# Expert stage: gathers dealt out evenly over the groups, last group and final norm in token halves

### Which function is being tuned?

```python
gate = softmax(top_s)                                   # 16 experts for each of 8 heads
act = gelu(einsum('thkd,td->thk', u_experts[eid], h))   # 16384 experts of one neuron
y = x + einsum('thk,thkd->td', gate * act, v_experts[eid])
y = y * rsqrt(mean(y * y, -1) + EPS) * norm_final
```

### What does the change do?

- The 544 indirect DMAs of the gathers are one stream, and 20 of them are issued in each group; before, a group had one whole slot of 17, some groups two. There are four row buffers in place of three, and the sum of rows is kept in two halves.
- ScalarE takes all four high parts of the next coefficients after its weight cast for the third unit of the group; before, two came after the cast for the second unit and two after that for the third.
- The last group is done in two token halves (256 columns, then 256), its four units being loaded and split twice. The squares of a unit are taken one unit later. The first half's norm and half of its scalings lie within the second half's matmuls; results go to buffers of their own and are stored two tiles at a time.
- The norm after the stage is gone as a block of its own; its code is in the stage, and one Ln on a dummy value stands ahead of the last root.
- One semaphore is merged into another at the memory load.

The core of the diff:

```diff
     place = region(HR, H_SIZE)
     chi = [place(f"chi{i}", [GRP, TP], F32R) for i in (0, 1)]
     clo = [place(f"clo{i}", [GRP, TP], F32R) for i in (0, 1)]
-    rows = [place(f"rows{i}", [KT, P]) for i in range(3)]
-    row_sum = place("row_sum", [KT, P])
-    slots_of = lambda group: range(min(group + (group + 5) // 6, SLOTS), min(group + 1 + (group + 6) // 6, SLOTS)) if group >= 0 else ()
+    rows = [place(f"rows{i}", [KT, P]) for i in range(4)]
+    row_sum.append(place("row_sum1", [KT // 2, P]))
+    ROW_DMAS, PER_GROUP = KT + 1, 20
+    slots_of = lambda group: [j for j in range(SLOTS) if (ROW_DMAS * (j + 1) - 1) // PER_GROUP == group]
 
     def pool_rows(pool, group):
 
-        for j in slots_of(group):
-            s = j % 3
-            if j >= 3:
-                pool.wait_ge(row_used, j - 2)
-            nc.gpsimd.indirect_dma_start(slot_h[:, j:j + 1], None, h_s.rearrange("k p (t o) -> (k p t) o", o=1),
-                                         bass.IndirectOffsetOnAxis(ap=slot_at[:, j:j + 1], axis=0)).then_inc(row_loaded[s], 16)
-            for o in range(KT):
+        for piece in range(PER_GROUP * group, min(PER_GROUP * (group + 1), ROW_DMAS * SLOTS)):
+            j, o = piece // ROW_DMAS, piece % ROW_DMAS - 1
+            s = j % 4
+            if o < 0:
+                if j >= 4:
+                    pool.wait_ge(row_used, j - 3)
+                nc.gpsimd.indirect_dma_start(slot_h[:, j:j + 1], None, h_s.rearrange("k p (t o) -> (k p t) o", o=1),
+                                             bass.IndirectOffsetOnAxis(ap=slot_at[:, j:j + 1], axis=0)).then_inc(row_loaded[s], 16)
+            else:
                 nc.gpsimd.indirect_dma_start(rows[s][:, o], None, a["units"].rearrange("u p (t n) -> (u p t) n", n=P),
                                              bass.IndirectOffsetOnAxis(ap=slot_row[:, j:j + 1], axis=0),
                                              element_offset=o // 4 * (P * KT * P) + o % 4 * (GRP * P)).then_inc(row_loaded[s], 16)
 
     def dve_row(dve, j):
-        s = j % 3
-        dve.wait_ge(row_loaded[s], 16 * (KT + 1) * (j // 3 + 1))
+        s = j % 4
+        dve.wait_ge(row_loaded[s], 16 * ROW_DMAS * (j // 4 + 1))
         nc.vector.tensor_tensor(slot_h[:, j:j + 1], slot_h[:, j:j + 1], slot_gate[:, j:j + 1], ALU.mult).then_inc(slots_kept, 1)
         dve.wait_ge(slots_kept, j + 2)
-        if j == 0:
-            ins = nc.vector.tensor_scalar(row_sum[:], rows[s][:], slot_h[:, j:j + 1], None, ALU.mult)
-        else:
+        if j:
             dve.wait_ge(row_used, j)
-            ins = nc.vector.scalar_tensor_tensor(row_sum[:], rows[s][:], slot_h[:, j:j + 1], row_sum[:], ALU.mult, ALU.add)
+        for b, total in enumerate(row_sum):
+            part = rows[s][:, KT // 2 * b:KT // 2 * (b + 1)]
+            if j == 0:
+                ins = nc.vector.tensor_scalar(total[:], part, slot_h[:, j:j + 1], None, ALU.mult)
+            else:
+                ins = nc.vector.scalar_tensor_tensor(total[:], part, slot_h[:, j:j + 1], total[:], ALU.mult, ALU.add)
         ins.then_inc(row_used, 1)
 
     def pe_sample(pe):
         pe.wait_ge(row_used, SLOTS)
         for k in range(KT):
-            ins = nc.tensor.matmul(pm[:, 0, 1, k * TS:(k + 1) * TS], row_sum[:, k], consts[:, C_SEL:C_SEL + TS], start=True, stop=True)
+            ins = nc.tensor.matmul(pm[:, 0, 1, k * TS:(k + 1) * TS], row_sum[k // (KT // 2)][:, k % (KT // 2)], consts[:, C_SEL:C_SEL + TS], start=True, stop=True)
         ins.then_inc(sample_out, 1)
 
...
         for r in (0, 1):
             for w in range(VU):
                 m = VU * r + w
-                if not (last and m >= 2 * VU - 2):
-                    load_unit(sp, i * (2 * VU) + (V0 + m + 2), (V0 + m) % 2)
+                load_unit(sp, i * (2 * VU) + (V0 + m + 2), (V0 + m) % 2, UNITS - 3 * VU + m + 2 if last and m >= 2 * VU - 2 else None)
                 if (r, w) == (0, 0):
                     for s in (0, 1):
                         sp.wait_ge(h_stored[s], 8 * P + PRIME)
                 if w == 0 and not last:
                     sp.wait_ge(coef_ready, i * (2 * GRP) + GRP * (r + 1))
                     load_group(sp, i * 2 + (r + 2), r)
-
-    def pair_pe(pe, i):
+        if last:
+            for w in range(VU - 2):
+                load_unit(sp, UNITS + w + 2, (V0 + w) % 2, UNITS - VU + w + 2)
+
+    def unit_pe(pe, i, r, n, cols, first=False):
+        slot = (V0 + n) % 2
+        pe.wait_ge(lo_ready, i * (2 * VU) + (V0 + n + 1))
+
+        def operand_ready(k):
+            pe.wait_ge(clo_ready, i * (2 * GRP) + (GRP * r + k + 1))
+
+        for d in range(4):
+            if d % 2 == 0:
+                pe.wait_ge(psum_free, i * (2 * KT) + (V0 + 4 * n + d))
+            products([out_slot(d)[:, 0, cols]],
+                     [(whi[:, slot, GRP * d + k], wlo[:, slot, GRP * d + k], [(chi[r][:, k, cols], clo[r][:, k, cols])]) for k in range(GRP)],
+                     before=operand_ready if first and d == 0 else None).then_inc(tiles_done, 1)
+
+    def pair_pe(pe, i, last):
         for r in (0, 1):
             for w in range(VU):
-                n = VU * r + w
-                slot = (V0 + n) % 2
-                pe.wait_ge(lo_ready, i * (2 * VU) + (V0 + n + 1))
-
-                def operand_ready(k):
-                    pe.wait_ge(clo_ready, i * (2 * GRP) + (GRP * r + k + 1))
-
-                for d in range(4):
-                    if d % 2 == 0:
-                        pe.wait_ge(psum_free, i * (2 * KT) + (V0 + 4 * n + d))
-                    products([out_slot(d)[:, 0, 0:TP]],
-                             [(whi[:, slot, GRP * d + k], wlo[:, slot, GRP * d + k], [(chi[r][:, k], clo[r][:, k])]) for k in range(GRP)],
-                             before=operand_ready if (w, d) == (0, 0) else None).then_inc(tiles_done, 1)
+                unit_pe(pe, i, r, VU * r + w, PART[0] if last and r else slice(0, TP), w == 0)
+
+    END = NGRP // 2 - 1
+    PART = [slice(0, TP // 2), slice(TP // 2, TP)]
+    WIDTH = [slice(0, TP // 2), slice(TP // 2, T)]
+    FINAL_SUM = [pu[:, 0, 1, 0:TP // 2], pu[:, 1, 1, 0:T - TP // 2]]
+    FIRST_TOTAL = 5
+    place = region(HR + 4 * 4 * GRP * TP, H_SIZE - 4 * 4 * GRP * TP)
+    y_out = [place(f"y_out{b}", [KT, w.stop - w.start]) for b, w in enumerate(WIDTH)]
+
+    def ahead_act(act, i, n):
+        split_hi(act, (V0 + n + 1) % 2, i * VU + ((V0 + n + 1) // 2 + 1), i * (2 * KT) + (V0 + 4 * n))
+
+    def squares_of(act, b, tiles):
+        for o in tiles:
+            taken(act, END * (2 * KT) + (V0 + KT * (b + 1) + o))
+            act.wait_ge(squares_summed, KT * b + o - 2 + (squares_before + 1 + PRIME))
+            nc.scalar.activation(squares[:, o % 2, 0:WIDTH[b].stop - WIDTH[b].start], x[:, o, WIDTH[b]], ACT.Square).then_inc(squared, 1)
+
+    def root(act, b):
+        act.wait_ge(total_ready, FIRST_TOTAL + b)
+        nc.scalar.activation(rinv[:, WIDTH[b]], FINAL_SUM[b], ACT.Ln, scale=1.0 / D, bias=vecs[:, V_EPS:V_EPS + 1]).then_inc(scale_logged, 1)
+        act.wait_ge(scale_logged, FIRST_TOTAL + b)
+        nc.scalar.activation(rinv[:, WIDTH[b]], rinv[:, WIDTH[b]], ACT.Exp, scale=-0.5).then_inc(scale_ready, 1)
 
     def pair_act(act, i, last):
         for r in (0, 1):
             for w in range(VU):
                 n = VU * r + w
-                if not (last and n == 2 * VU - 1):
-                    split_hi(act, (V0 + n + 1) % 2, i * VU + ((V0 + n + 1) // 2 + 1), i * (2 * KT) + (V0 + 4 * n))
-                if w < 2 and not (last and r):
-                    for q in (2 * w, 2 * w + 1):
+                ahead_act(act, i, n)
+                if w == 1 and not (last and r):
+                    for q in range(GRP):
                         act_coef(act, i * 2 + (r + 1), 1 - r, q)
                 if last and r:
                     if w == 0:
                         act.wait_ge(sum_cleared, sums_before + 1)
-                    for o in range(4 * w, 4 * w + 4):
-                        taken(act, i * (2 * KT) + (V0 + KT + o))
-                        act_square(act, x, o, o % 2, T, squares_before)
+                    if w:
+                        squares_of(act, 0, range(4 * w - 4, 4 * w))
+
+    def add_tile(dve, i, n, d, cols):
+        o = 4 * (n % VU) + d
+        finished(dve, i * (2 * KT) + (V0 + 4 * n + d + 1))
+        nc.vector.tensor_tensor(x[:, o, cols], out_slot(d)[:, 0, cols], x[:, o, cols], ALU.add).then_inc(psum_free, 1)
+
+    def scaled_out(dve, b, tiles):
+        for k in tiles:
+            nc.vector.scalar_tensor_tensor(y_out[b][:, k], x[:, k, WIDTH[b]], vecs[:, V_FINAL + k:V_FINAL + k + 1],
+                                           rinv[:, WIDTH[b]], ALU.mult, ALU.mult).then_inc(scaled_ready, 1)
 
     def pair_dve(dve, i, last):
         for n in range(2 * VU):
@@ -1645,12 +1648,9 @@
                     dve_row(dve, j)
             if last and n == 1:
                 dve_sample(dve)
-            if not (last and n == 2 * VU - 1):
```

(69 more changed lines are left out.)

### What does the profiler show before the change?

How to read it: one execution, slowest core, us unless ns; L and a number is a source line. 1 busy time by engine, 2 the same in 40 slices (tenths; PEclk the granted TensorE clock), 3 DMA queues, 4 the chain that set the end, 5 groups by cost and what they waited for, 6 DMA issues and landing times. The chain is left out here.

```text
span 5077.7 us, 80029 instructions
## 1 busy us (share of the span) xinstructions
PE 4875.7 (96%) x32881; PEld 4548.1 (90%) x32881; DVE 2611.5 (51%) x3759; ACT 1229.4 (24%) x1251; POOL 1758.1 (35%) x1065
## 2 busy tenths in 40 slices
PE   8999999899989999999999999999898989989897
PEld 8999888899969999999999999999787777878786
DVE  4455556533222336676777777400565556556554
ACT  3233333223121313222211111122121222122122
POOL 0000000020001003333333333334767777777832
PEclk9999999999989999999999999999999999999998
DMA  3233433332342234332444444443444444544432
GB/s 151 90 139 116 158 106 95 107 120 83 136 144 91 94 108 166 117 116 105 137 139 140 148 131 154 147 174 126 149 163 162 157 157 162 173 141 171 149 140 84
DMA packets 247261, 678.84 MB, mean 134 GB/s; under 512 B 22896, under 2 KB 131824, under 8 KB 190320
## 3 DMA queue, kind: packets, MB, share of 16 engines
q1 hardware_dynamic: 229744, 643.75, 36.0%
q0 software_dynamic: 17408, 33.61, 2.4%
HBM read 568.81 MB, written 108.46 MB: 133 GB/s over the span
## 5 line engine op out<-in xcount | busy, mean ns | idle before, releaser
L241 PE MATMUL pu<-xhi,whi 128*128 128x272 f32 x7456 | 1547.8, 289 | 28.5 <-DVE xlo L507 12.4
L241 PE MATMUL pu<-xhi,wlo 128*128 128x272 f32 x7456 | 1545.5, 289 | 0.0
L241 PE MATMUL pu<-xlo,whi 128*128 128x272 f32 x7456 | 1540.0, 288 | 0.0
L241 PEld LDWEIGHTS pu<-xhi,whi 128*128 128x128 f32 x7456 | 1173.9, 189 | 31.8 <-issue 24.1
L241 PEld LDWEIGHTS pu<-xlo,whi 128*128 128x128 f32 x7456 | 1174.3, 189 | 0.0
L241 PEld LDWEIGHTS pu<-xhi,wlo 128*128 128x128 f32 x7456 | 1166.7, 189 | 0.0
L225 ACT CAST whi<-raw 128x2048 fp32r<-128x2048 f32 x393 | 748.6, 1905 | 1461.8 <-PE pm L241 1049.1
L230 POOL TENSOR_TENSOR wlo<-raw,whi 128x2048 fp32r<-128x2048 f32 x128 | 600.1, 4688 | 1208.7 <-ACT whi L225 1208.7
L230 DVE TENSOR_TENSOR wlo<-raw,whi 128x2048 fp32r<-128x2048 f32 x265 | 649.5, 2451 | 391.9 <-ACT whi L225 384.4
L1548 POOL DMA_INDIRECT rows<-units,gcum x512 | 570.3, 1114 | 156.0 <-issue 156.0
L241 PE MATMUL pu<-chi,whi 128*128 128x512 f32 x1024 | 407.5, 398 | 86.4 <-DVE x L1653 84.5
(11 more groups left out here) (319 smaller groups left out, 4890.8 us busy)
## 6 DMA issues: line engine op xcount, KB each, us to landing
raw<-units SPq DMA_DIRECT2D x393, 1024.0 KB, 4.9
h_s<-h_out SPq DMA_DIRECT2D x128, 272.0 KB, 2.1
gate_s<-table SPq DMA_DIRECT2D x16, 2048.0 KB, 9.6
h_in<-h_s SPq DMA_DIRECT2D x32, 1024.0 KB, 8.2
gate_in<-gate_s SPq DMA_DIRECT2D x32, 1024.0 KB, 10.2
q_s<-q_out SPq DMA_DIRECT2D x32, 320.0 KB, 2.3
x<-xT SPq DMA_DIRECT2D x8, 1088.0 KB, 6.2
qh<-q_s SPq DMA_DIRECT2D x8, 1088.0 KB, 7.4
```

The source lines that it names most:

```text
L241: ins = nc.tensor.matmul(out, w, xs[b][m == 1], start=(first and n == 0 and m == 0), stop=(last and n == len(terms) - 1 and m == 2))
```

### How long did it take before?

| | before |
|---|---|
| time, median of 3 | 5078.21 us |
| the profiled execution, its own time | 5079.46 us |
| its span in the profile | 5077.7 us |
| mean granted TensorE clock (share of full) | 0.981 |
| PE busy | 4875.7 us (96%) |
| DVE busy | 2611.5 us (51%) |
| POOL busy | 1758.1 us (35%) |
| ACT busy | 1229.4 us (24%) |

### What was expected?

The gather stage was taken to run at TensorE's pace except for 84.5 us of waits for VectorE, caused by late GpSimd. 5078 - 64 (gather stage) - 7 (end) = 5007 us, range 4986 to 5045.

### What happened to the run time?

The kernel now needs 2.2% less time.

| | before | after |
|---|---|---|
| time, median | 5078.03 us (4 runs, 5076.91 to 5079.8) | 4966.65 us (4 runs, 4962.57 to 4974.02) |
| ratio to before | | 0.9782, 95% interval 0.9765 to 0.9799 |
| the profiled execution: time, span | 5079.46, 5077.7 us | 4974.02, 4972.2 us |
| PE busy | 4875.7 us (96%) | 4865.4 us (98%) |
| DVE busy | 2611.5 us (51%) | 2522.0 us (51%) |

What follows compares the result with a forecast made beforehand.

Steps and rivals of the forecast that it cites:

- The mechanism: Gather stage: two slots (60 us) overrun a 43.5 us group, gates come late, ScalarE waits; 20 DMAs per group prevent build-up.
- the term for this stage, 64 us: Gather stage: of 84.5 us that TensorE waits for VectorE, about 20 us stay, so this part gives 64 us.
- I keep about 20 us of stalls: Gather stage: collisions remain, as the product ahead of a row took 7.17 us during GpSimd's tensor work; 20 us kept.
- The sum: Whole kernel: 5078 less 64 us for the gather stage and 7 us for the end gives 5007 us.
- The end: After the last add: gain 14 us, less 2.5 us for half-width matmuls and 4 us for repeated splits; net 7 us.
- the forecast said 17 us: Last add to end of span: one half's chain, 16 half-width scalings and one store, about 17 us against 31.6.
- 6.5 were forecast: Last group in halves: half-width matmuls cost +2.5 us, loading and splitting four units again +4 us.
- 4 us of this cost as VectorE's: Last group: four units loaded and split again in 5.7 us each, tight for VectorE, +4 us.
- The way to a slower time: Gather stage: GpSimd's gates meet every group's row, 27 groups lose 4.4 us each, 5105 us; chance of slower 0.07.

### Why was the prediction wrong?

**The main cause** of the gain is the even dealing of the gathers. Before, every sixth group issued two slots, 34 DMAs or 48 us on GpSimd beside 12 us of coefficient work, where a group of matmuls lasts 43.5 us. GpSimd's gates (its products for the coefficients of the next group) came about 20 us late, ScalarE waited for them ahead of a weight cast, and TensorE stood 12.4 to 13.8 us, five times. A quarter of the 84.5 us, 20.9 us in 18 shorter waits (four of 2.77 us, one group after a long one, among them), came from VectorE's small product ahead of a row (the hidden values times their gates), which was held up where GpSimd's gates started before it. With 20 DMAs in every group and nothing else changed but the buffers that this needs, TensorE's waits for VectorE's adds fell from 84.5 to 2.9 us and the kernel took 4979.25 us in place of 5078.8. The same buffers with the old dealing took 5081.64 us, as long as before (5079.13 us).

**The mechanism was forecast right**: double groups make GpSimd late, ScalarE passes it on, an even stream removes it. The time (4966.65 us) was below the range (4986 to 5045 us) because the term for this stage, 64 us, was too small; the stage became 102.3 us shorter. Two steps of it failed.

- *"I keep about 20 us of stalls" for collisions of GpSimd and VectorE.* 1.3 us stayed. The forecast had seen the small product ahead of a row take 7.17 us beside GpSimd's tensor work, and took such collisions to remain. Before, they did cost TensorE about as much as it kept: 18 of the 32 products took 4.7 us or more, and behind each stood one of the 18 shorter waits, 20.9 us in all. But they went with the dealing too. In the full change this product takes 0.149 us in the median, and 4.70 us before: GpSimd's phase has moved, its gates start after the product. And where VectorE's work does overlap with GpSimd's, TensorE need not lose: with the even stream alone the gates lengthened from 1565 to 2184 ns each, and TensorE's waits were 2.9 us in all. The Trainium skill, "SBUF — State Buffer", section "SBUF: two separate sides", says that VectorE with two inputs in SBUF and GpSimd reading SBUF share one pair of ports as an exclusive lock, which the instruction that starts first holds to its end; the trace agrees in kind, with 7.17 us for the product that started 1.4 us after the gates and 0.15 us for one that started before them, but the 7.17 us go on past one instruction of GpSimd, to the end of the gates and of two of the coefficients' low parts behind them.
- *The sum took a stall for its standing time alone.* Not in it: the granted clock falls to 0.50 while TensorE stands, or as it starts again, and the first matmuls after start every 0.43 us in place of 0.227. Over the 30 groups TensorE's time outside the waits was 1327.6 us before and 1308.5 us after, 19 us less for the same 5760 matmuls. By the starts of the matmuls, 10.0 us of it stood behind the five long waits and 7.4 us behind the four of 2.77 us. The profile of before had it in sight: a granted clock of 0.97 in this stage.

Together: 64 + (20 - 1.3) + 19 = 101.7 us, where 102.3 us were measured.

**The end came near its forecast**, 7 us, in part by luck: against the kernel before, the traces show 6.8. From the last add to the end the forecast said 17 us, and it was 16.9 in place of 31.6. Against it the last group in halves grew from 43.7 to 51.6 us, 7.9 us where 6.5 were forecast: half-width matmuls start every 0.12 us, which is some 2 us more for 384 of them than for 192 of full width, and TensorE stood 2.57 us for GpSimd's sums ahead of the first half's total, after which the granted clock was 0.65 in 4 us. In the last units it is GpSimd's sums that set the pace, 12 in a row in 13.13 us. The forecast had 4 us of this cost as VectorE's, for splitting the weights again; the profile names no wait of TensorE for VectorE in the last group, so this term was right in size and wrong in cause. As whole kernels, the full change (4966.65 us) and the same without the new end (4976.62 us) differ by 10 us, in runs that did not stand side by side. Their traces agree with that more than with 7: from the sample rows to the end it is 126.7 us with the old end and 115.6 with the new. For the old end had itself become longer than in the kernel before (122.4 us); 2.8 us of this is TensorE's wait ahead of the old norm's sums, 8.75 in place of 5.97 us, for a reason that stays open.

**The way to a slower time did not come about.** The forecast named a loss of 4.4 us in each of 27 groups, should GpSimd's gates fall on the row's work. In before itself that overlap was already the usual case (18 rows of 32), and cost TensorE 0.3 to 2.8 us each time, mostly 0.3. After the change the gates never started ahead of the product closely enough to hold it up: its longest time is 0.151 us.

Open: why the full change varies by 11 us between executions (4962.57 to 4974.02 us). Before varied by 3 us in the four runs beside it, but by 10 in the seven of another time (5076.07 to 5086.06 us), so it need not be the change. One trace of it does not tell. The six traces start the groups at 3538.5 to 3546.8 us, latest in the full change, and no run shows what moves this.

### What carries over to other kernels?

Where a slow engine does side work between pieces of needed work, count its microseconds per period of the engine that bounds, in the worst period and not on average: here the mean load fitted, and every sixth period did not. Deal such work out in its smallest pieces, evenly, before moving waits about; the later wait alone shortened the long stalls by more than half, the even stream removed them. Look, too, at which work of another engine the side work meets: a quarter of the waits here came from that.

When a stall of TensorE is removed, count the standing time and the slow matmuls after it; the granted clock of the stage, and the matmuls' total beyond the waits, give the second part.

### What did the runs show of the hardware?

A short stall of TensorE can cost as much clock as a long one. Before, by the starts of the matmuls against their usual 0.227 us, 1.9 to 2.2 us were lost behind each of the five long waits and 1.7 to 1.9 us behind each of the four of 2.77 us. With only the place changed at which ScalarE asks for the coefficients (5046.21 us), the five long waits were 5.24 to 6.52 us in place of 12.4 to 13.8, and yet TensorE's time outside the waits, over 30 groups, was 1333.3 us, 5.7 more than before and 24 more than with the even stream alone (1309.0); 2.6 to 3.2 us were lost behind each of the five. The length of a wait does not decide alone: of five waits of 2.66 to 2.86 us in this run, three lost 1.9 us each and two 0.3. The windows of TensorE after one wait of 5.24 us in that run show the clock falling only as the wait ends, so that matmuls and not idle time run at 0.50 (us, busy, clock, DMA share, GB/s):

```profile
4722.00:4728.00 6.00, 0.76 (x3) 0.92 0.09 11
4728.00:4732.00 4.00, 4.00 (x10) 0.50 0.65 262
4732.00:4736.00 4.00, 4.00 (x15) 0.77 0.97 301
```

At 2.4 GHz 4 us hold 18 matmuls here; the two windows after the wait hold 10 and 15. The five waits were shortened by 63.6 - 27.5 = 36 us, and the stage became 30.1 us shorter (1412.1 to 1382.0).
